# One plain feed-forward block instead of two in a fp32r encoder block, and the second feed-forward sum of squares as two fp32r products asked for half a block later

### Which function is being tuned?

```python
x = x + jnp.concatenate([y_lru, y_att], axis=-1) @ w_out[i]
h = rmsnorm(x, g_ffn[i])                                   # x * rsqrt(mean(x*x) + eps) * g
x = x + jnp.square(jax.nn.relu(h @ w_ff1[i])) @ w_ff2[i]   # w_ff1: 1024 x 4096
gate = jax.nn.sigmoid(rmsnorm(x, g_ple[i]) @ w_ple_gate[i])
```

### Which lines change?

The constant of plain blocks goes from 2 to 1, so block 1 is worked by the Strassen scheme too. The right operands t1 to t4 are made from the residual itself by a multiply-and-add (`scalar_tensor_tensor` with the gain as the scalar) instead of from four scaled copies; only one quarter of the input, in four tiles, is still copied scaled by ScalarE. The order on VectorE and ScalarE behind the last `ffn_low` is another. The second feed-forward sum of squares becomes one of the split sums: ScalarE rounds the total, GpSimd makes the rest, and TensorE multiplies both by ones in fp32r, asked for in the second token half of the plain block instead of at the end of the first half.

```diff
-FIRST_FF = ((1, 2, 0, 3), (4, 5, 1, 2))
+FIRST_FF = ((1, 2, 4, 5),)
-SPLIT_SUMS = (SS_MIX, SS_MIX + 1, SS_ATT, SS_ATT + 1, SS_FFN, SS_PLE, SS_PLE + 1)
+SPLIT_SUMS = (SS_MIX, SS_MIX + 1, SS_ATT, SS_ATT + 1, SS_FFN, SS_FFN + 1, SS_PLE, SS_PLE + 1)
-PLAIN = 2
+PLAIN = 1
...
# GpSimd
-            pool.wait_ge(w_split, 2 * FF_FIRST + 3)
-            low(2 * FF_FIRST + 3)
+            total_rest(pool, SS_FFN + 1)
+            w1_prepare((1, 0, 1), 1, 32)
             w1_prepare((2, 0, 1), 0, 32)
...
# TensorE
-                        if b == 0 and hf == 0 and m == 1 and k == 6:
+                        if b == 0 and hf == 1 and m == 1 and k == 0:
                             sum_rows(SS_FFN + 1, acc, 7)
+            pe.wait_ge(t_ready[1], LT)
+            pe.wait_ge(t_ready[2], LT)
             for i in range(PRODUCTS):
-                if i < 4:
-                    pe.wait_ge(u_scaled, (3, 7, 4, 8)[i])
-                if i < 4:
-                    pe.wait_ge(t_ready[(2, 2, 1, 3)[i]], LT)
-                if i == 6:
-                    pe.wait_ge(t_ready[4], LT)
-                product(2, i)
+                if i in (1, 3):
+                    pe.wait_ge(u_scaled, 2 if i == 1 else 1)
+                if i in (3, 6):
+                    pe.wait_ge(t_ready[(3, 4)[i // 6]], LT)
+                product(PLAIN, i)
...
# ScalarE, behind the last ffn_split
-            piece_free(act, 10)
-            high(2 * FF_FIRST + 2)
-            high(2 * FF_FIRST + 3)
-            root(SS_FFN + 1, 7, r_ffn, D)
-            for k in range(KD):
-                ffn_scale(k, 1)
+            total_head(SS_FFN + 1)
...
+            t_high_part(1, (0, 1))
+            act.wait_ge(main_done, A0 + 16)
+            act.wait_ge(w_split, 2 * (FF_FIRST + 1))
+            w1_high_part(first, 1, 32, 0)
+            t_high_part(1, (2, 3))
+            root(SS_FFN + 1, 7, r_ffn, D)
+            t_high_part(2, (0, 1))
+            square_b22((0, 0, 1))
+            w1_high_part(first, 1, 32, 1)
+            w1_high_part(first, 1, 32, 2)
+            t_high_part(2, (2, 3))
...
# VectorE, in t_make (quarter 1 of four; the others alike)
-                    ins = dve.tensor_tensor(t_raw[1][:, k, :], n12, n11, ALU.subtract)
+                    src, scale, other, op = (k, 1), minus_ffn[:, k:k + 1], n12, ALU.add
...
+                ins = dve.scalar_tensor_tensor(out=t_raw[i][:, k, :], in0=xT[:, src[0], half(src[1])], scalar=scale,
+                                               in1=other, op0=ALU.mult, op1=op)
...
# VectorE, behind the last ffn_low
+            for i in (3, 1):
+                for k in range(LT):
+                    t_make(i, k)
+            for k in range(LT):
+                t_make(2, k)
+                t_low(1, k)
             first_relu(0, 1)
-            first_relu(0, 0)
-            w_low(2 * FF_FIRST + 2)
-            invert(SS_FFN + 1, r_ffn)
             for k in range(LT):
-                t_make(3, k)
+                t_make(4, k)
+                if k == 1:
+                    first_relu(0, 0)
+                t_low(2, k)
             sum_t3((0, 0, 1))
             for k in range(LT):
-                t_make(1, k)
+                t_low(3, k)
+            invert(SS_FFN + 1, r_ffn)
             first_relu(0, 2)
             first_relu(0, 3)
```

More of the change, by code:

```diff
@@ L49 @@
 FF_FIRST = IN_PIECES + OUT_PIECES
-GATE_FIRST = FF_FIRST + 2
+GATE_FIRST = FF_FIRST + 1
 IN_GROUPS = 4 * IN_PIECES
@@ L195, in build @@
                 3: h_lo[:, 0:LT, 0:HALF], 4: at("t4_lo", Q, [P, LT, HALF], F32R)}
-        t_raw = {1: raw[0][0], 2: raw[1][0], 3: at("t3_raw", Y, [P, LT, HALF]), 4: raw[1][1]}
+        t_raw = {1: x_scale, 2: at("t2_raw", T + 8 * KB, [P, LT, HALF]), 3: at("t3_raw", Y, [P, LT, HALF]),
+                 4: at("t4_raw", Q, [P, LT, HALF])}
         late = at("late", KV, [P, 2, HALF])
@@ L233, in build @@
         c_tanh, c_exp = lam[:, 4, :], lam[:, 5, :]
+        minus_ffn = lam[:, 0, :]
         bank = [ctx.enter_context(nc.psum_tensor(f"bank{i}", [P, HALF], F32)) for i in range(8)]
@@ L576, in load_step @@
                 sp.dma_start(right_raw[o][:, :], src).then_inc(ring_in[RING_SEM[o]], 16)
+            sp.wait_ge(main_done, A0 + 16)
+            load_w1(w1_pairs[0, 1], 1)
             spill_b22((0, 0, 1), u_b22[0, 0])
@@ L583, in _ @@
             spill_b21((0, 0, 1), u_b21[0, 0])
-            spill_b22((1, 0, 1), u_b22[0, 1])
-            sp.wait_ge(ff1_done, 8)
+            sp.wait_ge(w1_split, PRODUCTS)
             load_w1(w1_pairs[1, 1], 1)
             load_w2(w2_pairs[0, 0])
+            spill_b22((1, 0, 1), u_b22[0, 1])
             spill_b11((1, 0, 1), u_b11[0, 1])
@@ L623, in _ @@
             spill_b21((14, 0, 1), u_b21[7, 0])
-            sp.wait_ge(w1_split, PRODUCTS * 13)
+            sp.wait_ge(w1_split, PRODUCTS * (FF_BLOCKS - PLAIN - 1))
             load_step(0)
-            sp.wait_ge(w1_split, PRODUCTS * 14)
+            sp.wait_ge(w1_split, PRODUCTS * (FF_BLOCKS - PLAIN))
             load_step(1)
-            sp.wait_ge(prod_done, PRODUCTS * 13 + 2)
+            sp.wait_ge(prod_done, PRODUCTS * (FF_BLOCKS - PLAIN - 1) + 2)
             for s in range(2, 5):
                 load_step(s)
-            sp.wait_ge(prod_done, PRODUCTS * 13 + 3)
+            sp.wait_ge(prod_done, PRODUCTS * (FF_BLOCKS - PLAIN - 1) + 3)
             for s in range(5, 7):
@@ L640, in _ @@
             spill_b21((15, 0, 1), u_b21[7, 1])
-            sp.wait_ge(prod_done, PRODUCTS * 14)
+            sp.wait_ge(prod_done, PRODUCTS * (FF_BLOCKS - PLAIN))
             for s in range(8, STEPS):
@@ L742, in low @@
                 def low(i):
-                    pool.wait_ge(w1_high, at_block(b, PRODUCTS, i + 1 - 2 * PRODUCTS))
+                    pool.wait_ge(w1_high, at_block(b, PRODUCTS, i + 1 - PLAIN * PRODUCTS))
                     pool.tensor_tensor(slot_lo[i], w1_left(raw, i), slot_hi[i], ALU.subtract).then_inc(w1_split, 1)
-                if b != (2, 0, 1):
-                    pool.wait_ge(w1_split, at_block(b, PRODUCTS, -2 * PRODUCTS))
+                if b != (PLAIN, 0, 1):
+                    pool.wait_ge(w1_split, at_block(b, PRODUCTS, -PLAIN * PRODUCTS))
                 pool.wait_ge(w1_in[e], use)
                 pool.tensor_tensor(s1_raw, a21, a22, ALU.add).then_inc(s_made, 1)
-                pool.wait_ge(s_made, at_block(b, 4, -7))
+                pool.wait_ge(s_made, at_block(b, 4, 1 - 4 * PLAIN))
                 pool.tensor_tensor(a21, a11, a21, ALU.subtract).then_inc(s_made, 1)
                 low(0)
-                if b != (2, 0, 1):
-                    pool.wait_ge(prod_done, at_block(b, PRODUCTS, 2 - 3 * PRODUCTS))
+                if b != (PLAIN, 0, 1):
+                    pool.wait_ge(prod_done, at_block(b, PRODUCTS, 2 - (PLAIN + 1) * PRODUCTS))
                 pool.tensor_tensor(s2_raw, s1_raw, a11, ALU.subtract).then_inc(s_made, 1)
-                pool.wait_ge(s_made, at_block(b, 4, -5))
+                pool.wait_ge(s_made, at_block(b, 4, 3 - 4 * PLAIN))
                 pool.tensor_tensor(s4_raw, a12, s2_raw, ALU.subtract).then_inc(s_made, 1)
-                pool.wait_ge(s_made, at_block(b, 4, -4))
+                pool.wait_ge(s_made, at_block(b, 4, 4 - 4 * PLAIN))
                 for i in range(1, PRODUCTS):
                     low(i)
-            pool.wait_ge(w_split, 2 * FF_FIRST + 3)
-            low(2 * FF_FIRST + 3)
+            total_rest(pool, SS_FFN + 1)
+            w1_prepare((1, 0, 1), 1, 32)
             w1_prepare((2, 0, 1), 0, 32)
             with pool.Fori(0, 6) as g:
-                w1_prepare((3, g, 2), 1, 32 * g + 32)
+                w1_prepare((3, g, 2), 1, 32 * g + 64)
                 w1_prepare((4, g, 2), 0, 32 * g + 64)
-            w1_prepare((15, 0, 1), 1, 32 * 7)
+            w1_prepare((15, 0, 1), 1, 32 * 8)
             for s in range(STEPS):
@@ L1018, in product @@
                 if i == 4:
-                    pe.wait_ge(p5_read, b - 1)
+                    pe.wait_ge(p5_read, b - PLAIN + 1)
                 if i == 5:
-                    pe.wait_ge(p1_read, b - 1)
+                    pe.wait_ge(p1_read, b - PLAIN + 1)
                 if i == 6:
-                    pe.wait_ge(c22_made, b - 1)
-                pe.wait_ge(w1_split, PRODUCTS * b + (i + 1 - 2 * PRODUCTS))
+                    pe.wait_ge(c22_made, b - PLAIN + 1)
+                pe.wait_ge(w1_split, PRODUCTS * (b - PLAIN) + i + 1)
                 hh, hl = right(i, h_hi, t_hi), right(i, h_lo, t_lo)
@@ L1034, in _ @@
                 for hf in range(2):
[L1035 to L1038, removed]
+                    if hf == 0:
+                        pe.wait_ge(main_free, A0 + 14)
                     for k, m in [(k, m) for k in range(KD) for m in range(2)]:
-                        if b == 0 and m == 0:
+                        if m == 0:
                             pe.wait_ge(ffn_ready, KD * hf + k + 1)
                         c = k * 256 + m * P
-                        n = (n1, n2)[b]
```

(146 more changed lines are left out.)

34 lines of the change are left out of this document (12 added, 22 removed).

### What did one profiled run look like?

How to read it: one execution, slowest core, us unless ns; L and a number is a source line. 1 busy time by engine, 2 the same in 40 slices (tenths; PEclk the granted TensorE clock), 3 DMA queues, 4 the chain that set the end, 5 groups by cost and what they waited for, 6 DMA issues and landing times.

```text
span 1029.2 us, 13894 instructions
## 1 busy us (share of the span) xinstructions
PE 1021.0 (99%) x4780; PEld 836.2 (81%) x4780; DVE 765.8 (74%) x906; ACT 526.0 (51%) x940; POOL 500.0 (49%) x350
## 2 busy tenths in 40 slices
PE   9999999999999999999999999999999999999997
PEld 7877788777888888888888888888888888888897
DVE  7988787888798787787787777865875765754658
ACT  7567745655677534334434355443555463653234
POOL 0000052343304797887887556444656555741221
PEclk9999999999999999999999999999999999999998
DMA  9111102102003667767767698568985564600004
GB/s 347 43 31 53 41 0 93 41 9 72 3 1 133 243 238 263 277 241 266 278 242 259 242 349 320 202 207 285 321 266 167 192 199 151 218 1 1 1 1 164
DMA packets 63980, 166.28 MB, mean 162 GB/s; under 512 B 6960, under 2 KB 9008, under 8 KB 61872
## 3 DMA queue, kind: packets, MB, share of 16 engines
q1 hardware_dynamic: 63088, 164.43, 45.7%
q10 hardware_dynamic: 832, 1.05, 0.3%
HBM read 115.12 MB, written 50.33 MB: 161 GB/s over the span
## 4 chain that ended last, share of the span: by engine, by line
PE 99%; DMA 0%; DVE 0%; ACT 0%; issue 0%; SPq 0%; DVEq 0%
PE bank L815 32%; PE bank L817 31%; PE bank L816 31%; PE bank L930 1%; PE bank L960 1%; PE bank L901 1%; PE bank L945 1%; PE bank L885 0%; DMA vec<-in_vectors 0%; PE bank L881 0%; DVE xT L2334 0%; PE bank L914 0%; PE bank L882 0%; PE bank L1154 0%; PE bank L1151 0%; PE bank L846 0%
## 5 line engine op out<-in xcount | busy, mean ns | idle before, releaser
L815 PE MATMUL bank<-h_hi,w_hi 128*128 128x512 f32 (+1 forms) x574 | 220.9, 385 | 0.1
L816 PE MATMUL bank<-h_lo,w_hi 128*128 128x512 f32 (+1 forms) x574 | 217.0, 378 | 0.0
L817 PE MATMUL bank<-h_hi,w_lo 128*128 128x512 f32 (+1 forms) x574 | 216.9, 378 | 0.0
L773 POOL TENSOR_TENSOR left_lo<-left_raw,left_hi 128x512 fp32r<-128x512 f32 x88 | 124.9, 1427 | 105.1 <-ACT left_hi L1532 104.8
L2161 DVE TENSOR_TENSOR right_lo<-right_raw,right_hi 128x512 fp32r<-128x512 f32 x88 | 119.0, 1366 | 56.5 <-ACT right_hi L1533 56.2
L815 PE MATMUL bank<-right_hi,left_hi 128*128 128x512 f32 x352 | 136.9, 389 | 0.0
L816 PE MATMUL bank<-right_lo,left_hi 128*128 128x512 f32 x352 | 136.9, 389 | 0.0
L817 PE MATMUL bank<-right_hi,left_lo 128*128 128x512 f32 x352 | 136.9, 389 | 0.0
L815 PEld LDWEIGHTS bank<-h_hi,w_hi 128*128 128x128 f32 x574 | 108.0, 188 | 28.4 <-issue 6.3
L817 PEld LDWEIGHTS bank<-h_hi,w_lo 128*128 128x128 f32 x574 | 108.0, 188 | 20.3
L816 PEld LDWEIGHTS bank<-h_lo,w_hi 128*128 128x128 f32 x574 | 108.0, 188 | 19.7 <-issue 0.5
(11 more groups left out here) (250 smaller groups left out, 2032.9 us busy)
## 6 DMA issues: line engine op xcount, KB each, us to landing
w_raw<-in_w_ff SPq DMA_DIRECT2D x28, 512.0 KB, 5.4
right_raw<-u_b SPq DMA_DIRECT2D x56, 256.0 KB, 4.4
w_set<-in_w_ff SPq DMA_DIRECT2D x26, 512.0 KB, 5.6
w_sums<-w_set SPq DMA_DIRECT2D x13, 1024.0 KB, 3.9
left_raw<-w_sums SPq DMA_DIRECT2D x48, 256.0 KB, 3.9
left_raw<-in_w_ff SPq DMA_DIRECT2D x40, 256.0 KB, 3.0
u_b<-u SPq DMA_DIRECT2D x16, 512.0 KB, 3.0
u_t<-usq SPq DMA_DIRECT2D x16, 512.0 KB, 6.4
```

What stands on the lines that cost most here:

```text
L773: pool.tensor_tensor(left_lo[o][:, :], left_raw[o][:, :], left_hi[o][:, :], ALU.subtract).then_inc(left_ready, 1)
L815: pe.matmul(o, whi, hh, start=first, stop=False, skip_group_check=onto)
L816: pe.matmul(o, whi, hl, start=False, stop=False, skip_group_check=onto)
L817: return pe.matmul(o, wlo, hh, start=False, stop=last, skip_group_check=onto)
```

### What were the times without the change?

| | before |
|---|---|
| time, median of 3 | 1031.58 us |
| the profiled execution, its time / its span | 1030.97 us / 1029.2 us |
| TensorE matmul busy | 1021.0 us (99%), 4780 matmuls |
| VectorE busy | 765.8 us (74%) |
| ScalarE busy | 526.0 us (51%) |
| GpSimd busy | 500.0 us (49%) |
| chain that ended last, by engine | PE 99% |
| mean granted TensorE clock | 0.997 |

### Did it help?

Slower: a run takes 1.7% more time than it did.

The changed kernel takes 1049.29 us (median of 5 runs, 1048.65 to 1050.43) against 1032.09 us for the kernel before on the same chip: a ratio of 1.0171, 95% interval 1.0157 to 1.0185.

The account below looks back on a forecast made before the run. The prediction took TensorE to bound the kernel: 1031.6 us, less 3.15 us of saved work, plus 6.5 us of waiting for t2 and 1 us of lowered clock, gave 1035.9 us, with a range of 1031.5 to 1038.0 us.

### Why was the prediction right or wrong?

The main cause of the measured 17.2 us is that the second plain block had been TensorE's work while VectorE and ScalarE made the operands t1 to t4 of the Strassen scheme. Without it TensorE stands still for 10.97 us ahead of its first Strassen product and then runs the first eight matmuls of it at the lower clock. With the t tiles cut to a sixteenth, and TensorE reading quarters of the scaled input in their place (part of the computation left out), the time fell from 1049.29 to 1036.42 us. The rest, 7.5 us, is a second wait with its lowered clock ahead of the next block, which the order of ScalarE's instructions sets.

- *TensorE bounds the kernel, and the change takes away 3.15 us of its work.* Right: 2.72 us by count, and the sum cost 0.47 instead of 0.88 us. With the t tiles cut to a sixteenth and two groups of ScalarE's instructions put earlier or later in its order, the new waits came to 3.2 us in all, and the kernel took 1031.74 us, as before.
- *TensorE will wait at the first Strassen product for t1 and t2.* Right in place and in kind: TensorE was ready at 311.8 (forecast 311.4), and the wait was put down to the low part of t2.
- *That wait is 6.5 us, as VectorE ends its low parts at 301.2 and has 17 us of work from there.* The mechanism was right and the size wrong: the gap was 10.97 us. VectorE's low parts ended at 304.2, because GpSimd, which the change starts early on block 1's weights and on the sum's rest, ran beside them: eight tiles took 8.50 instead of 5.38 us. The t work behind took 18.5 instead of 17 us, for the same reason: single tiles took 1.17 or 1.79 us instead of 0.74 us. The slow tiles ended 0.55 us behind the GpSimd instruction beside them. With GpSimd's four weight sums cut to a sixteenth, which takes away a part of this, TensorE's wait was 7.7 instead of 10.8 us. I took VectorE's durations from a stretch in which GpSimd was idle, though the diff moves GpSimd's work into it.
- *The lowered clock behind the gap costs 1 us.* Right in kind; it was 1.67 us, and it was paid a second time.
- *Later waits find slack, since VectorE and GpSimd keep ahead of seven products.* This step failed. A whole block of 84 matmuls later, ahead of block 2, TensorE waited another 5.46 us and lost 2.05 us more to the lowered clock, 7.5 us that were not in the sum. I looked at how busy the engines are and not at the order in which ScalarE works: in the first Strassen block it stands at steps that wait for VectorE's late reciprocal and for GpSimd's sums, and a square that the next block's first product hangs on is behind them. It is not just an echo of the late t tiles: with the t tiles cut it still was 4.1 us. With two groups of ScalarE's instructions put elsewhere in its order and the t tiles whole, it was 1.2 us, and no slow matmul followed.

So the direction was right. Of the distance from 1035.9 to 1049.3 us, 4.5 us are the first wait, 0.7 us the clock behind it, and 7.5 us the second wait with its clock. Of the 0.7 us that are left, 0.5 us is the base: the kernel before took 1032.1 us beside these runs, and 1031.6 us in the forecast.

### What carries over to other kernels?

Before a piece of the bounding engine's work is taken out, ask what the other engines do beneath it: the work saved here (2.7 us) was the cover of a chain of some 18 us. When a change moves work to an engine that had been idle, the durations of its neighbours are no longer those of the profile before; take them from a stretch where both were busy. And a chain through an engine that works in order is read from the order of its instructions, not from its busy share: ScalarE was half idle, and still held up the next block.

### What did the runs show of the hardware?

- VectorE beside GpSimd: a multiply-and-add of 128x512 in fp32 with two SBUF operands took 0.74 us alone, and up to 1.79 us while GpSimd ran a two-input instruction; a subtraction with its second operand in a PSUM bank kept to 0.67 or 0.68 us either way. Each of the six slow tiles ahead of the first Strassen product ended 0.54 to 0.55 us behind the end of a GpSimd instruction beside it, so the cost looks like a wait for that end. GpSimd's own first weight sum took 1.74 us beside VectorE's low parts, and 1.29 us in later blocks. One GpSimd instruction of 1.5 us cost VectorE 1.04 us.
- TensorE's clock: in a gap of 10.8 us it fell from the upper level to the lower one (granted 0.98 in the row over its first 4 us, 0.50 in the row over the next 6), and the first matmuls behind it ran 0.43 us apart instead of 0.23. Behind gaps of 3.6 to 5.3 us it was low as well, and the loss was not smaller (2.05 us behind the gap of 5.3 us, against 1.67 us behind the long one). Behind gaps of 1.2 and 1.4 us it stayed at the upper level. A wait of TensorE of 3.6 us or more thus cost more than its length here, and two such waits paid twice. The Trainium skill, "TensorE: Matmul & The Clock Gate", section "What's actually happening", describes the throttled clock as the default, which activity releases. The trace agrees: 0.50 late in the gap, while TensorE stood idle, and 0.97 again only behind eight matmuls.
